# Dense units: one half of the tokens after the other, in place of both halves in alternation

### What is the reference?

```python
z = rms_norm(x, g_mix) @ w_in                                   # 1024 -> 3584
x = x + jnp.concatenate([o_a, o_r], axis=-1) @ w_out            # 1024 -> 1024
h = rms_norm(x, g_ffn)
return x + (jax.nn.silu(h @ w_gate) * (h @ w_up)) @ w_down      # 1024 -> 2816 -> 1024
```

### What was edited?

A helper `half_passes` does the three passes of one k-tile for one half. `tile_passes`, which did both halves under each pass, now does three passes for half 0 and then three for half 1. A unit without `ready` (no wait for each k-tile) goes through all its k-tiles for half 0, then through all for half 1; `midway`, which stood ahead of the middle k-tile, stands between the halves. A unit with `ready`, and the places that call `passes` or `tile_passes` themselves, change half once in each k-tile.

```diff
             def tile_passes(bank, slot, k, nk, tile):
 
+                for half in range(2):
+                    last = half_passes(bank, slot, k, nk, tile, half)
+                return last
+
+            def half_passes(bank, slot, k, nk, tile, half):
+
                 for i, (w, part) in enumerate(PASSES):
-                    for half in range(2):
-                        last = nc.tensor.matmul(ps[:, bank + half, 0:HALF], weights(w, slot, nk)[:, k, :],
-                                                tile[:, part, HALF * half:HALF * half + HALF],
-                                                start=k == 0 and i == 0, stop=k == nk - 1 and i == 2)
+                    last = nc.tensor.matmul(ps[:, bank + half, 0:HALF], weights(w, slot, nk)[:, k, :],
+                                            tile[:, part, HALF * half:HALF * half + HALF],
+                                            start=k == 0 and i == 0, stop=k == nk - 1 and i == 2)
                 return last
...
-                for k in range(nk):
-                    if ready:
+                if ready:
+                    for k in range(nk):
                         ready(k)
-                    if midway and k == nk // 2:
-                        midway()
-                    last = passes(bank, slot, k, nk, src)
+                        last = passes(bank, slot, k, nk, src)
+                else:
+                    for half in range(2):
+                        if midway and half:
+                            midway()
+                        for k in range(nk):
+                            last = half_passes(bank, slot, k, nk, src[:, k], half)
                 last.then_inc(w_used, 1)
```

### What does the profiler show before the change?

One profiled execution on the slowest core, in us unless ns is written; L12 is line 12 of the kernel. 1 busy time (PEld: TensorE's weight loads), 2 busy tenths in 40 slices (PEclk: granted clock), 3 DMA queues, 4 the chain that ended last, 5 costly groups with the idle time before them and its releaser, 6 DMA issues. The chain is left out here.

```text
span 1435.6 us, 29067 instructions
## 1 busy us (share of the span) xinstructions
PE 1424.4 (99%) x10924; PEld 1382.3 (96%) x10924; DVE 1000.4 (70%) x1946; ACT 630.4 (44%) x1097; POOL 46.9 (3%) x89
## 2 busy tenths in 40 slices
PE   9999999999999999999999999999999999999999
PEld 8998889999999999999999988899999999999998
DVE  6348765879997359995442677567899953799732
ACT  5233444746554125553232244456465531455421
POOL 2001100100000000000010011001000000000000
PEclk9999999999999999999999999999999999999999
DMA  7323421342333324323253253115143332433332
GB/s 218 98 65 121 129 60 49 112 113 73 104 88 90 99 61 118 88 80 100 69 147 88 60 158 88 50 52 164 54 106 89 98 92 61 117 89 88 93 90 75
DMA packets 226511, 136.23 MB, mean 95 GB/s; under 512 B 4776, under 2 KB 220512, under 8 KB 226416
## 3 DMA queue, kind: packets, MB, share of 16 engines
q1 hardware_dynamic: 220240, 113.82, 28.3%
q0 software_dynamic: 5936, 20.82, 4.5%
q10 hardware_dynamic: 240, 0.32, 0.1%
HBM read 122.04 MB, written 8.18 MB: 91 GB/s over the span
## 5 line engine op out<-in xcount | busy, mean ns | idle before, releaser
L1749 PE MATMUL ps<-act,hi_down 128*128 128x288 f32 x1364 | 237.3, 296 | 0.0
L1749 PE MATMUL ps<-mix,hi_of 128*128 128x288 f32 x1216 | 212.5, 297 | 1.1 <-DVE lo_of L1053 0.5
L1892 PE MATMUL ps<-mix,hi_of 128*128 128x288 f32 x1024 | 211.3, 300 | 0.0
L1749 PEld LDWEIGHTS ps<-act,hi_down 128*128 128x128 f32 x1364 | 200.6, 189 | 0.0
L1749 PEld LDWEIGHTS ps<-mix,hi_of 128*128 128x128 f32 x1216 | 178.7, 189 | 2.5 <-DVE lo_of L1053 1.1
L1892 PEld LDWEIGHTS ps<-mix,hi_of 128*128 128x128 f32 x1024 | 162.6, 188 | 10.4 <-issue 8.0
L901 ACT ACTIVATE hi_S<-sum_S 128x512 fp32r<-128x512 f32 x176 | 109.9, 631 | 106.8 <-PE ps L2155 79.1
L1892 PE MATMUL ps<-mix,lo_of 128*128 128x288 f32 x512 | 150.8, 295 | 0.0
L1749 PE MATMUL ps<-act,lo_down 128*128 128x288 f32 x682 | 146.1, 296 | 0.0
L2155 PE MATMUL ps<-sums_a,hi_A 128*128 128x288 f32 x704 | 143.0, 296 | 1.3 <-DVE lo_S L1483 1.0
L2155 PE MATMUL ps<-sums_b,hi_S 128*128 128x288 f32 x704 | 142.5, 295 | 0.0
(11 more groups left out here) (272 smaller groups left out, 2721.7 us busy)
## 6 DMA issues: line engine op xcount, KB each, us to landing
raw_of<-in_w_in SPq DMA_DIRECT2D x56, 512.0 KB, 3.8
raw_down<-in_w_down SPq DMA_DIRECT2D x32, 704.0 KB, 4.5
pair_raw<-in_w_gate SPq DMA_DIRECT2D x42, 512.0 KB, 4.0
pair_raw<-in_w_up SPq DMA_DIRECT2D x42, 512.0 KB, 5.2
raw_of<-in_w_out SPq DMA_DIRECT2D x16, 512.0 KB, 4.1
mix<-att POOLq DMA_DIRECT2D x8, 576.0 KB, 5.8
strip_even<-bias_lines POOLq DMA_DIRECT2D x8, 320.0 KB, 6.0
strip_odd<-bias_lines POOLq DMA_DIRECT2D x8, 320.0 KB, 5.4
```

What stands on the lines that cost most here:

```text
L1749: last = nc.tensor.matmul(ps[:, bank + half, 0:HALF], weights(w, slot, nk)[:, k, :], tile[:, part, HALF * half:HALF * half + HALF], start= ...
L1892: last = nc.tensor.matmul(ps[:, half_bank(i), 0:HALF], weights(w, n % 2, KD)[:, k, :], mix[:, k, part, HALF * half:HALF * half + HALF], st ...
```

### How fast was the old version?

| | before |
|---|---|
| median of 3 runs, us | 1435.09 (1435.02 to 1436.1) |
| the profiled execution's own time, us | 1437.39 |
| its span, us | 1435.6 |
| PE busy | 1424.4 us (99%), 10924 matmuls |
| PEld busy | 1382.3 us (96%), 10924 weight loads |
| DVE busy | 1000.4 us (70%) |
| ACT busy | 630.4 us (44%) |
| mean DMA rate | 95 GB/s |
| granted TensorE clock, mean | 1.0 |
| dense units (L1749): matmuls with high weights | x1364 (down projection), x1216 and x64 (other projections) |

### Faster or slower?

Change in run time: -0.16%.

| | before | after |
|---|---|---|
| median, us (22 runs each) | 1436.28 (1434.9 to 1436.9) | 1433.88 (1432.87 to 1434.51) |
| ratio after / before | | 0.9984, 95% interval 0.9978 to 0.999 |
| the profiled execution's own time, us | 1437.39 | 1434.35 |
| its span, us | 1435.6 | 1432.5 |
| PE busy, us | 1424.4 | 1421.3 |

What follows compares the result with a forecast made beforehand. The prediction took TensorE, busy 99% of the span, to bound the kernel. 569 x 0.005 = 2.8 us plus a guessed 0.2 us for 92 k-tiles made 3.0 us less: 1432.1 us, between 1431.0 and 1434.0.

Steps and rivals of the forecast that it cites:

- TensorE bounds the kernel and nothing else comes to bind: Whole kernel: TensorE is busy 99% of the span, so only matmul pace counts; VectorE and weight transfers have slack.
- The dense units would take on the pace of the half units: Dense units: 0.395 us for half 0 plus 0.400 for half 1, 0.795 us a k-tile, 0.005 less than before.
- half 0's quicker pace would carry over: Dense units: half 0's 0.395 us against half 1's 0.400, seen in half units, assumed to hold, reason not in the rows.
- The 92 k-tiles that change half inside themselves: Of 661 dense k-tiles, the 92 that change half inside each k-tile: some part of 0.5 us, say 0.2, gained.
- The 61 units that change half once: Dense units holding 569 k-tiles: 569 x 0.005 = 2.8 us gained.
- The fear that each of 61 changes of half would break the stream for 0.08 us: Dense units, half 0 no quicker: 61 x 0.08 = 4.9 us added, 1440.0 us; slower by over 0.2% had chance 0.04.
- the sum of 3.0 us: All dense units: 2.8 us from 569 k-tiles plus 0.2 us from the other 92, 3.0 us less.
- The larger chance was put on a gain above 0.2%: Whole kernel: faster by over 0.2%, below 1432.2 us, chance 0.53; within 0.2%, chance 0.43.
- the bound of 2.9 us: Whole kernel: the 0.2% limit for counting as faster, a time below 1432.2 us.

### Why the prediction held in its mechanism and fell just short in its size

The main cause of the measured 0.16%: half 0's tokens start at a place that TensorE reads a little quicker (0.395 us for three matmuls of 288 columns) than half 1's (0.400 us), and in the alternation the whole stream ran at half 1's pace (0.800 us for six). With the halves apart, half 0 gets its own pace. A kernel with the order of before, half 1 merely read from token 256 in place of 288 (32 tokens are computed twice and 32 left out), took 1430.37 us beside 1436.41 us, more than twice the gain of the change. A kernel in the order of after with both passes at half 1's place took 1436.55 us, no gain at all.

The prediction step by step:

- TensorE bounds the kernel and nothing else comes to bind: this held. PE was busy 99% of the span before and after, its waits ahead of dense matmuls stayed at 0.5 and 0.5 us, and its busy time fell by 3.1 us together with the span.
- The dense units would take on the pace of the half units, the first projection's later tiles that run through one half of the tokens at a time already before: 0.395 + 0.400 us a k-tile in place of 0.800. This held for the units that go through one half after the other: the trace of after has 0.395 and 0.400 us.
- That half 0's quicker pace would carry over was taken for granted, for a reason the rows didn't tell. It did, and the runs narrow the reason down. It is not the PSUM bank: with both halves in one bank and the old order the kernel took 1436.05 us (before 1436.41), and with the new order but a bank that changed with every matmul 1434.01 us. It goes with where the first token lies. What in the chip makes the difference stays open, and the place is not all that counts: with one bank and the old order, the first layer's output projection ran at 0.780 us a k-tile in the one trace, the second layer's at 0.800.
- The 92 k-tiles that change half inside themselves were given 0.2 us by a guess. This step failed: in the two profiled executions they took 75.61 us before and 75.62 after, so they gave nothing.
- The 61 units that change half once were given 2.8 us, and this held: their starts took 456.32 us before and 453.56 after, 2.76 us less.
- The fear that each of 61 changes of half would break the stream for 0.08 us: no break. The three steps around a change are 0.39, 0.39 and 0.41 us long.
- So the sum of 3.0 us is 2.75 in the traces of the dense units. By the medians of the whole kernel it was 2.4 us (1.4 to 3.2 by the ratio's interval); the 0.35 us between the two lie inside that interval, and no run tells them apart from noise. The two profiled executions differ by 3.1 us in span, but 0.31 of that is in matmuls ahead of the first layer that the change doesn't touch. The larger chance was put on a gain above 0.2%, and it came out at 0.16%; with the bound of 2.9 us next to a sum of 3.0, the two sides were hardly to be told apart.
- The forecast time, 1432.1 us, lies 1.8 us under the measured 1433.88: 0.6 of it is that sum, and 1.2 is the kernel before, whose median rose from 1435.09 with 3 runs to 1436.28 with 22. That leaves the measured time only 0.1 us inside the upper end of the range, 1434.0.

### What carries over to other kernels?

When TensorE is busy throughout, compare the distances between matmul starts in stages that do the same work in another order or at other addresses: a difference of one or two ns, times the number of matmuls, is the gain to be had. Here it went with where a moving float32 tile starts, so a cut of the tokens (or a pad) that starts the halves a multiple of 256 B apart is worth trying before the loop is reordered; 1024 B was quick here, and that this holds with a correct split of the tokens wasn't tried. Read such a pace over a whole unit and count off where the unit begins: starts are shown to 0.01 us, and a difference of 0.002 us a k-tile needs many of them. A group's busy time can rise (237.3 to 271.9 us here) while its work gets faster, when what changes is which neighbours overlap.

### What did the runs show of the hardware?

- Matmuls of 128x128 weights and 288 float32r columns started 131.7 ns apart (0.790 us / 6) or 133.3 ns apart (0.800 / 6), at the full granted clock, by the start of the moving tile: with the halves in alternation, starts 1024 B apart 0.791 us for six, 960 B apart 0.796, 896 and 1152 B apart 0.800 (960 and 896 B in one run each). What inside the chip makes the difference stays open.
- With half of the matmuls at half 1's place (token 288 on), all went at its pace: six matmuls, three of each half, took 0.800 us, as long as six all at half 1's place (0.400 + 0.400), not the mean of 0.790 and 0.800. It made no difference whether the halves changed with every matmul (8.80 us for eleven k-tiles) or after every three (8.79). With one in three off the step, in the gate and up products, it was the mean: 0.3965 us for three.
- The steps of such a stream are not even. In the trace of before, 918 of 3914 steps between matmuls of dense units were 140 ns long, about one in four, and the others some 131; the 133.3 ns is their mean.
- A change of PSUM bank with every matmul cost nothing in the order of after: 1434.01 us with it, 1433.88 us without (both beside 1436.3 to 1436.4 us of before). In the order of before, one bank for both halves gave 1436.05 us beside 1436.41, within the noise; but 43 k-tiles of one layer ran at 0.780 us there, and why is open.

The Trainium skill, page "SBUF — State Buffer", section "Operand start alignment", says that an fp32 operand must start at a multiple of 4 bytes, as a rule that "is about legality, not speed". The runs agree in that all four starts ran; their pace was not the same (0.791 to 0.800 us for six). The Trainium skill, page "TensorE: Matmul & The Clock Gate", section "Back-to-back issue gap", puts the gap of a matmul taken by itself, at the upper clock, at N / 2.4 + 2.5 ns, which is an estimate of 122.5 ns for 288 columns. The trace has 131.7 to 133.3 ns with a weight load for every matmul, and the measurement decides.
